# Two weight tiles of the up-projection carried in the stream of the output projection

## The diff under test

In each layer of the second phase the first two tiles of `up2` move into the stream of `out2`, as its entries 2 and 3; `out2` has 10 entries and `up2` 42. GpSimd splits entries 2 and 3 into rows of `actl` and `yl` (not into `wh` and `wl`) once `merge` has ended on TensorE, and the first unit of `up2` reads its weights from there. The first two entries of the shortened `up2`, the weights of the second unit, are split into `wh` and `wl` when the last two tiles of `out2` are done. The loop over the tiles of `out2` on TensorE is written out.

```diff
-    ... "merge": (24, 1536), "out2": (8, 1024), "up2": (44, 1024), "down2": (16, 1536),
+    ... "merge": (24, 1536), "out2": (10, 1024), "up2": (42, 1024), "down2": (16, 1536),
...
+        first_unit = [tuple(t[:, n:n + 2, :].rearrange("p a n -> p (a n)") for t, n in places)
+                      for places in (((actl, 18), (actl, 20)), ((yl, 8), (yl, 10)))]
...
-            def split(name, b):
+            def split(name, b, first=0):
                 count, width = SEGMENTS[name]
-                with pool.Fori(0, count // 2) as i:
+                with pool.Fori(first, count // 2) as i:
...
+            def split_out2(b):
+                split_one("out2", b, 0, -1)
+                split_one("out2", b, 1, 0)
+                split_one("out2", b, 2, 0, first_unit[0])
+                split_one("out2", b, 3, 0, first_unit[1])
+                for n in range(4, 10):
+                    split_one("out2", b, n, n - 3)
+
+            def split_up2(b):
+                split_one("up2", b, 0, -3)
+                split_one("up2", b, 1, -2)
+                split("up2", b, 1)
+
             with pool.Fori(0, LAYERS2) as layer:
                 for n in SEG2:
-                    split(n, here(PHASE_OF.get(n, n), layer))
+                    b = here(PHASE_OF.get(n, n), layer)
+                    if n == "out2":
+                        split_out2(b)
+                    elif n == "up2":
+                        split_up2(b)
+                    else:
+                        split(n, b)
...
+            def mixed_tiles(b):
+                for i in range(4):
+                    n = b["e"] + 2 * i + (2 if i else 0)
+                    for s, (bank, taken, key) in enumerate(((PA, pa_taken, "a"), (PB, pb_taken, "b"))):
+                        if s == 0:
+                            pe.wait_ge(m_split, b["m"] - 1)
+                        pe.wait_ge(taken, b[key] + i + 1)
+                        project(bank[:, :], s, n + s, rhs=lambda k: (mh[:, k, :], ml[:, k, :]),
+                                last_of=(m_split, b["m"]) if s == 0 else None).then_inc(entry_done, 1)
...
                 if squared:
+                    b = {**b, "e": b["e"] - 2}
...
-                                pe.wait_ge(w_split, b["e"] + s + 3)
-                            last = three(bank[:, :], wsl(s, k), hs(k), k == 0, k == DT - 1)
+                                pe.wait_ge(w_split, b["e"] + s - 6 + 3)
+                            last = three(bank[:, :], tuple(t[:, k * P:k * P + P] for t in first_unit[s]), hs(k), k == 0, k == DT - 1)
...
-                out_tiles(H("out2", l), lambda k: (mh[:, k, :], ml[:, k, :]), m_split, H("out2", l)["m"], 1)
+                mixed_tiles(H("out2", l))
...
+                b = {**b, "e": b["e"] - 2} if two else b
...
+        per["out2"].append(np.concatenate([mixed[:2], units[:2], mixed[2:]]))
+        per["up2"].append(units[2:])
```

More of the change, by code:

```diff
@@ L33 @@
     "axial_kv": (2, 1024), "pool": (6, 1024), "axial_q": (6, 512), "na_q0": (2, 1024),
-    "na_v": (4, 1024), "na_qk": (6, 1024), "merge": (24, 1536), "out2": (8, 1024), "up2": (44, 1024), "down2": (16, 1536),
+    "na_v": (4, 1024), "na_qk": (6, 1024), "merge": (24, 1536), "out2": (10, 1024), "up2": (42, 1024), "down2": (16, 1536),
 }
@@ L2255, in weight_streams @@
         per["merge"].append(np.concatenate([gates, br], 3).transpose(1, 0, 2, 3).reshape(24, P, 1536))
-        per["out2"].append(stationary(a["w_out_2"][l]))
+        mixed = stationary(a["w_out_2"][l])
         val, gate, d = feed_forward(a["w_up_2"][l], a["w_down_2"][l])
-        per["up2"].append(interleave(gate, val))
+        units = interleave(gate, val)
+        per["out2"].append(np.concatenate([mixed[:2], units[:2], mixed[2:]]))
+        per["up2"].append(units[2:])
         per["down2"].append(d)
```

## The computation

```python
for l in range(DEPTH):                       # two layers
    h = rmsnorm_2(x, norm_mix_pre[l])
    ...                                      # three branches ya, yb, yc and their gates
    z = jnp.einsum('bsnc,ncd->bsnd', ys, w_branch[l])
    merged = jnp.sum(gates * z, axis=2)
    mix = jnp.einsum('bsd,de->bse', merged, w_out[l])
    x = x + rmsnorm_2(mix, norm_mix_post[l])
    h = rmsnorm_2(x, norm_ffn_pre[l])
    f = conv_gated_mlp(h, w_up[l], conv_w[l], conv_b[l], w_down[l])
    x = x + rmsnorm_2(f, norm_ffn_post[l])
```

## Baseline

| what | value |
|---|---|
| time, median of 3 (lowest to highest) | 3049.95 us (3049.78 to 3053.14) |
| profiled execution, its own time | 3053.7 us |
| its span in the trace | 3051.6 us |
| mean granted TensorE clock, share of full speed | 0.997 |
| TensorE busy | 2990.5 us, 98% of the span |
| VectorE busy | 1361.0 us, 45% |
| ScalarE busy | 794.5 us, 26% |
| GpSimd busy | 1659.5 us, 54% |
| chain that ended last: TensorE's share | 93% |

### One profiled run, no edit

One profiled execution on the slowest core, in us unless ns is written; L12 is line 12 of the kernel. 1 busy time (PEld: TensorE's weight loads), 2 busy tenths in 40 slices (PEclk: granted clock), 3 DMA queues, 4 the chain that ended last, 5 costly groups with the idle time before them and its releaser, 6 DMA issues.

```text
span 3051.6 us, 44054 instructions
## 1 busy us (share of the span) xinstructions
PE 2990.5 (98%) x14668; PEld 2363.1 (77%) x14668; DVE 1361.0 (45%) x2331; ACT 794.5 (26%) x1455; POOL 1659.5 (54%) x1254
## 2 busy tenths in 40 slices
PE   8999999999999999999999999999999999999998
PEld 6767888887678888777688878888767788778886
DVE  3345444223444442344434477640543444576622
ACT  2343222113432210153511132210362411222201
POOL 4434666664256666533266656667323366566674
PEclk9999999999999999999999999999999999999999
DMA  6352323323123333213222223332214222223232
GB/s 158 95 160 82 97 96 110 104 83 92 34 76 96 96 103 104 94 44 79 73 83 99 87 76 96 96 110 96 66 38 102 65 93 97 78 83 96 96 114 79
DMA packets 99753, 276.72 MB, mean 91 GB/s; under 512 B 38014, under 2 KB 38782, under 8 KB 99634
## 3 DMA queue, kind: packets, MB, share of 16 engines
q1 hardware_dynamic: 97184, 269.03, 28.2%
q10 hardware_dynamic: 2450, 6.13, 0.9%
HBM read 271.39 MB, written 11.54 MB: 93 GB/s over the span
## 4 chain that ended last, share of the span: by engine, by line
PE 93%; DVE 3%; issue 2%; ACT 1%; POOL 0%; DMA 0%; DVEq 0%; ACTq 0%; POOLq 0%
PE PA L514 13%; PE PA L516 12%; PE PA L515 12%; PE PB L514 10%; PE PB L516 10%; PE PB L515 10%; PE S L709 3%; PE O L760 3%; PE O L514 3%; PE O L515 3%; PE O L516 3%; PE T L620 3%; PE O L546 1%; PE S L608 1%; PE T L608 1%
## 5 line engine op out<-in xcount | busy, mean ns | idle before, releaser
L472 POOL TENSOR_TENSOR wl<-raw,wh 128x1024 fp32r<-128x1024 f32 (+3 forms) x410 | 1112.6, 2714 | 32.9
L469 POOL TENSOR_TENSOR zero<-zero 128x1 f32<-128x1 f32 x410 | 81.1, 198 | 1308.4 <-PE PA L516 553.1
L514 PE MATMUL PA<-hh,wh 128*128 128x512 f32 x1152 | 469.9, 408 | 9.1 <-DVE hl L1565 9.1
L470 POOL CAST wh<-raw 128x1024 fp32r<-128x1024 f32 (+3 forms) x410 | 470.1, 1147 | 0.0
L516 PE MATMUL PA<-hh,wl 128*128 128x512 f32 x1152 | 450.0, 391 | 0.0
L515 PE MATMUL PA<-hl,wh 128*128 128x512 f32 x1152 | 449.8, 390 | 0.0
L514 PEld LDWEIGHTS PA<-hh,wh 128*128 128x128 f32 x1152 | 216.7, 188 | 100.9 <-issue 50.3
L514 PE MATMUL PB<-hh,wh 128*128 128x512 f32 x720 | 287.8, 400 | 1.2 <-DVE tmps L1961 1.2
L516 PE MATMUL PB<-hh,wl 128*128 128x512 f32 x720 | 280.9, 390 | 0.0
L515 PE MATMUL PB<-hl,wh 128*128 128x512 f32 x720 | 280.6, 390 | 0.0
L515 PEld LDWEIGHTS PA<-hl,wh 128*128 128x128 f32 x1152 | 216.9, 188 | 46.5 <-issue 5.1
(11 more groups left out here) (358 smaller groups left out, 5376.8 us busy)
## 6 DMA issues: line engine op xcount, KB each, us to landing
raw<-in_w_up SPq DMA_DIRECT2D x176, 512.0 KB, 3.5
raw<-in_w_down SPq DMA_DIRECT2D x64, 768.0 KB, 4.3
raw<-in_w_merge SPq DMA_DIRECT2D x48, 768.0 KB, 4.3
raw<-in_w_out SPq DMA_DIRECT2D x30, 512.0 KB, 3.5
strips_na<-in_rpb SPq DMA_DIRECT2D x1, 7620.0 KB, 32.0
raw<-in_w_pool SPq DMA_DIRECT2D x12, 512.0 KB, 3.5
raw<-in_w_na_qk SPq DMA_DIRECT2D x12, 512.0 KB, 3.5
raw<-in_w_na_v SPq DMA_DIRECT2D x8, 512.0 KB, 3.6
```

The source lines that it names most:

```text
L469: nc.gpsimd.tensor_tensor(zero[:, :], zero[:, :], zero[:, :], ALU.add)
L470: nc.gpsimd.tensor_copy(wh[s][:, 0:width], raw[s][:, 0:width]).then_inc(w_head, 1)
L472: nc.gpsimd.tensor_tensor(wl[s][:, 0:width], raw[s][:, 0:width], wh[s][:, 0:width].bitcast(F), ALU.subtract).then_inc(w_split, 1)
L514: mm(dst, h_, rh, start=first, stop=False)
```

## A guess before measuring

The prediction took TensorE as the bound, with GpSimd's readiness of split weights deciding. Over two layers, a 4.1 us stall less 1.5 us saved gave 2 x (4.1 - 1.5) = 5.2 us more, 3055.2 us, range 3051.8 to 3058.6 us.

## On the chip

About level: a run takes 0.36% more time than it did.

The changed kernel takes 3062.27 us (median of six, 3061.15 to 3063.84); the kernel before, timed beside it, 3051.35 us (3049.78 to 3053.14). The ratio is 1.0036, with a 95% interval of 1.0023 to 1.0049: slower by 10.9 us, and by 7.0 to 15.0 us within the interval. The prediction was 3055.2 us with a range that ended at 3058.6 us. The profiled execution took 3062.64 us itself, with a span of 3060.5 us.

A forecast was written before the change was run, and what follows sets the result against it.

The forecast's parts named there:

- The largest chance, 0.55: The chance given to a time within 0.2% of the kernel before; slower had 0.41 and faster 0.04.
- a new stall: At the third tile of out2, TensorE waits for weights wanted at 2621.07 but split by about 2625.1: about 4.1 us a layer.
- a wait that is removed: At the second unit of up2, TensorE's 1.34 us wait for a split goes; with the slow restart, 1.5 us a layer.
- the slow restart behind it: TensorE's slow restart after the wait at up2's second unit, counted within the 1.5 us a layer saved.
- splits back to back follow each other every 3.55 us: GpSimd's pace in out2's stream, used to place entry 2's end near 2617.8 and entry 4's split by about 2625.1.
- The prediction's own reading of the split at 2610.25 us: GpSimd's split of out2's entry 1, ahead of the two added splits, read as running from 2610.25 to about 2614.2.
- The chain of transfers: In out2, entry 3's transfer starts at 2614.2 and takes 3.5 us; entry 4's waits for buffer 0 until 2617.8, lands about 2621.4.
- Later entries catch up: After out2's third tile no further stall is expected, since a tile keeps TensorE longer than a split keeps GpSimd.
- nothing hides the stall: The stall of about 4.1 us a layer counts in full, because the norm follows out2 serially.

## Afterwards

### Why the prediction came out wrong

**Where the work acts, and which way.** The argument that the time is decided by whether GpSimd has each weight tile split when TensorE comes to it was right, and so was the direction of the forecast: slower. The forecast of 5.2 us more (3055.2 us) was about half of what was measured, 10.9 us (3062.27 against 3051.35 us beside it), and the measured time lies 3.7 us above the end of the range. The largest chance, 0.55, stood on a change within 0.2%; it was 0.36%.

**The main cause of the measured outcome** is the new stall at the third tile of the output projection. Two more transfers and two more splits stand in the stream ahead of that tile's weights, and TensorE idles 5.15 us there in each layer; then its granted clock drops to 0.50 of full speed and the next 5 us of matmuls cost 2.3 to 2.6 us more. The output projection takes 51.2 and 51.5 us instead of 43.7. The step that gives 1.6 us a layer back, the second unit of the up-projection, cannot pay for it: 2 x (7.6 - 1.6) = 12.0 us, which the interval of the timed ratio (7.0 to 15.0 us) holds. With the two tiles put last in the stream, the stall and the fall of the clock in this stage were gone, and the kernel took 3054.57 us.

**Which steps failed.** The sum was 2 x (4.1 - 1.5) = 5.2 us: a new stall less a wait that is removed, for two layers. It had no term for the slower clock behind the stall, which cost 4.9 us over both layers, and its stall was too small by 1.05 us a layer, 2.1 us over both. These two make up nearly all of the difference between 5.2 and the 12.0 us of the traces.

**What was removed: right.** The prediction counted 1.5 us a layer for TensorE's wait ahead of the second unit and the slow restart behind it. The traces give 1.62 and 1.65 us.

**The fall of the clock: missing.** The prediction allowed about 0.16 us for a slow restart behind the old wait of 1.34 us, and nothing behind the new stall of 4.1 us. Where it read the kernel before, in the output projection and the stages around it, no wait was longer than 1.3 us and the granted clock stayed at 1.00. Elsewhere that same trace held the effect: behind a wait of 2.51 us at 271 us the clock was 0.50 for about 3 us. Behind an equal wait at this place the changed kernel's clock did not fall, so the rows before showed that a fall can follow, not that it must. With matmuls into an unused bank put into the new stall, so that only 0.7 us of idle time was left, the clock stayed at 1.00 and 2.1 and 2.5 us a layer came back, while the stall itself ended at the same time. In the changed kernel the matmuls behind the stall start 0.43 us apart, and 0.23 us once the clock is back. The Trainium skill, in "TensorE: Matmul & The Clock Gate", section "Wait — 56ns, not 53.3ns?", gives 426.7 ns from start to start of 512-column matmuls at the lower level and 215.7 ns at the upper; the trace agrees at the lower level and has about 0.01 us more at the upper.

**The size of the stall: too small.** The step was "splits back to back follow each other every 3.55 us", and from it a stall of 4.1 us. The three splits ahead of the third tile took 4.06, 4.02 and 3.9 us, and the stall was 5.15. Two of them began late, because VectorE was in an operation on two operands in SBUF. GpSimd's small first operation at 2616.99 us takes 0.64 us instead of 0.20, and the cast behind it starts at 2617.58, as VectorE's write of `ml` ends (2615.71 + 1.88 = 2617.59); the second cast starts at 2621.64, as VectorE's addition ends (2620.16 + 1.48 = 2621.64). These are the rows of VectorE (timeline, after):

```profile
2615.71 1.88 DVE L2051 TENSOR_TENSOR ml<-tmps,mh 128x512 f32 x1 [0.92 <-ACT mh L1482]
...
2620.16 1.48 DVE L1606 TENSOR_TENSOR acc<-acc,tmps 128x512 f32<-128x512 f32 x1
```

The Trainium skill, in "SBUF — State Buffer", section "Who interferes with whom", says that a VectorE instruction with two inputs in SBUF and a GpSimd instruction that reads SBUF block each other, the second one until the first ends; the trace agrees, with these two ends 0.01 us or less from the two starts. The third split's subtraction took 2.66 us instead of 2.40, beside another such addition. The pair of splits from which 3.55 us was taken, 2677.83 and 2681.38 us in the kernel before, came from a stretch where VectorE was idle until 2680.90 us (timeline of VectorE, before):

```profile
2680.90 3.35 DVE L1555 RECIPROCAL rs<-acc 128x512 f32<-128x512 f32 x1 [6.33 <-ACT acc L1273]
```

The prediction's own reading of the split at 2610.25 us, which runs to 2614.2, already gave 3.95 us for a split at the place that the change touches.

**The chain of transfers: held, but with nothing to spare.** The prediction let each transfer land 3.5 us after its buffer came free. In the changed kernel the transfer of the third tile's weights was issued at 2621.3 us and landed 3.5 us later, about 0.3 us before GpSimd came to it, so the splits set the end. With the extra splits cut to one column, the buffers came free closer together, two transfers overlapped, the third tile's weights landed 5.3 us after their buffer came free, and the stall was still 2.9 and 3.3 us; that the overlap made them late was not tried by itself. So even splits that cost nothing would have left a loss at this place: that kernel took 3058.20 us.

**"Later entries catch up", "nothing hides the stall": right.** There is one stall in each layer, at that tile, and the output projection ends later by the stall and the slow matmuls behind it.

**The start of the sum.** It was counted from 3049.95 us, a median of three; six executions gave 3051.35, so 1.4 us of the miss is the base.

### What to carry to other kernels

In a double-buffered stream that runs close to its consumer, each tile put in early holds back the one that is needed next by its transfer and its split, so count the slack of each turn (here 5.44 us of TensorE against 3.6 us of GpSimd) before moving two turns into it. When a change makes a new wait on TensorE, look at the granted clock of the stretch behind it and price the slower matmuls too; look through the whole trace before for a wait of like length. Take the duration of a GpSimd step from a stretch where VectorE is doing what it will be doing at the new place.

### What the runs showed of the hardware

Behind one idle stretch of 5.0 us, in a kernel that otherwise kept TensorE at a clock of 1.00 in this stage, the clock fell to 0.50; it fell behind stretches of 2.9 and 3.3 us too. With matmuls into an unused bank and 0.7 us idle it did not. Behind a wait of 2.51 us it fell in the profiled execution of the kernel before and did not in that of the changed kernel. The slow level outlasts the wait: about 5 us of real work ran at it, so a wait of 5.0 us cost 7.4 to 7.8 us.

Two transfers of 512 KB under way together landed 2.5 us apart (1725.72 and 1728.23 us): the first 3.5 us after its issue, as is the median of these transfers, the second 5.0 us after its own.
